# MoE expert tiles of 32 tokens in place of 64, and TensorE's tile program per ring slot in two bodies with nested counted loops

## What was changed

Both layers take tiles of 32 tokens. By the unchanged code, `GRP` becomes 4, so `gate_up` has 32 matmuls of 256 columns in four column groups, `down` has 16 of 256 columns, `x_T` has 2 transposes and `h_T` one. A unit's output is stored by four DMAs and not two. The pieces in which a partition's weights are read become 4 KB long and not 8 KB. The programs of TensorE's further units change form: one body for the first unit of an expert, one body for all others in two nested loops.

```diff
-TILES = (64, 64)
+TILES = (32, 32)
...
                     unit(slot, prev_slot, prev_use)
+                    if TILES[l] == 32:
+                        with pe.If(n > 0):
+                            with pe.Fori(0, (MAXJ[l] + 1) // 3) as o:
+                                with pe.If(o * 3 < n):
+                                    with pe.Fori(0, 3) as j:
+                                        with pe.If(o * 3 + j < n):
+                                            unit(slot, slot, use)
+                        return
                     with pe.If(n > 0):
                         unit(slot, slot, use)
                         with pe.If(n > 1):
```

## What the kernel has to compute

```python
def _grouped_moe(h, router_w, router_b, w_gate, w_up, w_down):
    gates = _route(h, router_w, router_b).astype(h.dtype)
    y = jnp.zeros_like(h)
    for e in range(N_EXPERTS):                       # 16
        act = jax.nn.silu(h @ w_gate[e]) * (h @ w_up[e])   # 1024 -> 512, twice
        y = y + gates[:, e:e + 1] * (act @ w_down[e])      # 512 -> 1024
    return y
...
# layer 0: 512 tokens (context and latent); layer 1: the 256 latent tokens
```

## Where the time went without the edit

| what | value |
|---|---|
| measured time, median of 3 | 1152.81 us (1151.6 to 1155.58) |
| profiled execution: time, span | 1151.52 us, 1149.9 us |
| TensorE matmul busy | 920.6 us (80%) |
| TensorE weight load busy | 369.7 us (32%) |
| VectorE, ScalarE, GpSimd busy | 423.7, 192.7, 112.1 us |
| L878 (`gate_up`) instructions | 1280, first at 358.2, last at 1112.0 us |
| L890 (`down`) instructions | 640, first at 379.3, last at 1120.9 us |
| 480 to 520 us (layer 0's experts) | PE busy 40.00 of 40 us, DMA share 0.59, 210 GB/s |
| 520 to 560 us | PE busy 40.00 of 40 us, DMA share 0.84, 334 GB/s |
| 560 to 600 us | PE busy 40.00 of 40 us, DMA share 1.00, 407 GB/s |
| 600 to 640 us (end of layer 0's experts) | PE busy 34.15 of 40 us, DMA share 1.02, 427 GB/s |
| 850 to 900 us (start of layer 1's experts) | PE busy 33.89 of 50 us, DMA share 0.54, 200 GB/s |
| 950 to 1000 us | PE busy 47.36 of 50 us, DMA share 1.01, 420 GB/s |
| 1000 to 1050 us | PE busy 39.95 of 50 us, DMA share 1.01, 421 GB/s |
| gate, up, down loads | 32 of each, 2048 KB each |

### Its profile

The page is one execution under the profiler, slowest core; times in us unless marked ns, Lnnn a source line. Parts: engine busy times, 40 slices in busy tenths (PEclk is TensorE's granted clock), DMA queues, the critical chain, the costliest instruction groups (busy, mean ns, idle before and its releaser), DMA issues.

```text
span 1149.9 us, 11471 instructions
## 1 busy us (share of the span) xinstructions
PE 920.6 (80%) x3902; PEld 369.7 (32%) x3903; DVE 423.7 (37%) x862; ACT 192.7 (17%) x398; POOL 112.1 (10%) x191
## 2 busy tenths in 40 slices
PE   2799999779824889999998379898818999887880
PEld 2344334224411223333332134465312333222220
DVE  1189999947431111111111153684331112110113
ACT  3101001051300000000000152484200001000002
POOL 1000000120021101111110400000020111101001
PEclk9899999979956989999999779999858999998995
DMA  9988567498275899667999734502474889999954
GB/s 347 330 329 374 215 255 293 154 415 330 114 306 203 347 421 402 242 255 274 405 418 430 312 126 165 219 3 111 159 283 160 314 336 423 419 422 421 421 231 155
DMA packets 58717, 331.70 MB, mean 288 GB/s; under 512 B 5783, under 2 KB 14023, under 8 KB 29862
## 3 DMA queue, kind: packets, MB, share of 16 engines
q1 hardware_dynamic: 42272, 278.41, 60.3%
q0 software_dynamic: 15920, 52.18, 12.0%
q10 hardware_dynamic: 480, 0.51, 0.1%
HBM read 304.26 MB, written 26.90 MB: 288 GB/s over the span
## 4 chain that ended last, share of the span: by engine, by line
PE 44%; DMA 27%; issue 12%; DVE 10%; ACT 3%; POOL 1%; SPq 1%; DVEq 1%; POOLq 0%; ACTq 0%
DMA W<-in_moe_w_up 21%; PE bank L878 15%; PE bank L839 7%; PE bank L890 7%; PE bank L970 5%; DMA W<-in_w_mod 3%; PE bank L745 2%; DVE odd_sum L1095 2%; DVE P L1095 2%; PE bank L1002 2%; PE bank L1019 1%; PE bank L795 1%; DMA W<-xs_d,slot 1%; ACT W L710 1%; DMA P<-xs_d 1%
## 5 line engine op out<-in xcount | busy, mean ns | idle before, releaser
L878 PE MATMUL bank<-W,P 128*64 128x512 f32 x1280 | 308.5, 637 | 49.5 <-DMA W<-in_moe_w_up 30.5
L878 PEld LDWEIGHTS bank<-W,P 128*64 128x64 f32 x1280 | 95.0, 146 | 234.3 <-issue 229.1
L1223 DVE COPY P<-bank 128x512 f32<-128x512 f32 x42 | 29.1, 692 | 363.8 <-PE bank L745 363.8
L890 PE MATMUL bank<-W,P 128*64 128x512 f32 x640 | 146.1, 598 | 1.1 <-DVE P L1239 1.1
L795 PE MATMUL bank<-W 128*128 128x512 f32 x256 | 113.4, 602 | 1.6 <-DVE W L1076 1.6
L839 PE MATMUL bank<-W,P 128*128 128x512 f32 x192 | 85.4, 607 | 6.6 <-ACT P L617 5.9
L745 PE MATMUL bank<-small,P 128*128 128x128 f32 x248 | 48.7, 307 | 46.9 <-DVE P L1229 43.5
L515 POOL DMA_DIRECT2D xs_d<-E x76 | 40.6, 536 | 467.7 <-ACT E L656 464.8
L1095 DVE SCALAR_TENSOR_TENSOR P<-vpad,par,P 128x512 f32 x104 | 77.6, 746 | 0.0
L1095 DVE SCALAR_TENSOR_TENSOR odd_sum<-vpad,par,odd_sum 128x512 f32<-128x512 f32 x104 | 77.6, 746 | 0.0
L650 ACT ACTIVATE P<-bank 128x256 f32<-128x256 f32 x40 | 15.4, 384 | 331.6 <-PE bank L878 331.6
(11 more groups left out here) (224 smaller groups left out, 692.8 us busy)
## 6 DMA issues: line engine op xcount, KB each, us to landing
W<-in_moe_w_gate SPq DMA_DIRECT2D x32, 2048.0 KB, 11.0
W<-in_moe_w_up SPq DMA_DIRECT2D x32, 2048.0 KB, 15.5
W<-in_moe_w_down SPq DMA_DIRECT2D x32, 2048.0 KB, 13.6
W<-in_w_mod SPq DMA_DIRECT2D x16, 2048.0 KB, 11.9
W<-in_w_mod SPq DMA_DIRECT2D x12, 1024.0 KB, 17.0
P<-xs_d POOLq DMA_DIRECT2D x44, 256.0 KB, 7.0
xs_d<-E POOLq DMA_DIRECT2D x76, 128.0 KB, 6.1
xs_d<-zrow POOLq DMA_DIRECT2D x1, 8704.0 KB, 46.7
```

What stands on the lines that cost most here:

```text
L878: last = nc.tensor.matmul(bank[0][TILES[l] * h:TILES[l] * (h + 1), 0:2 * F // g].rearrange("p (u f) -> p u f", u=2), xt[:, j, q, :], gu_w[ ...
L890: last = nc.tensor.matmul(bank[2][TILES[l] * h:TILES[l] * (h + 1), 0:D // g], ht[:, j, q, :], d_w[slot][:, n * q + j, h * D // g:(h + 1) * ...
L1223: V_.tensor_copy(XT[l].rearrange("p (j q t) -> p j q t", j=n, q=g), bank[4][:, 0:D // g].rearrange("p (j t q) -> p j q t", j=n, q=g)).then ...
```

## Forecast, written ahead of the run

TensorE was taken to bound layer 0's experts, weight loads layer 1's. Layer 0 units -13, empty rounds +8, layer 1 -8, smaller pieces +3 sum to -10 us: 1143 us, range 1118 to 1180.

## On the chip

The edit cost 2.5% of the run time.

The changed kernel takes 1183.46 us (median of four runs, 1180.91 to 1186.36); the kernel before, timed beside it, 1153.78 us. The ratio is 1.0246, 95% interval 1.0223 to 1.0269: slower by 2.5%, outside the range of 1118 to 1180 us. The profiled span is 1179.2 us.

What follows compares the result with a forecast made beforehand.

Steps and rivals of the forecast that it cites:

- about 0.5 us per expert: Nested loops: empty rounds with nothing on TensorE cost this much per expert, giving back 8 us.
- The adverse case: In layer 0, short instructions at 72 ns and branches costing 1 us or more per expert; about 1185 us; slower 0.30.
- the price and number of the units: Layer 0: 39 units of 32 tokens at 6.5 us each, 254 us, which is 13 us less than before.
- a floor: Short matmuls at L1002 take 72 ns, so a floor per instruction is near; 60 ns taken instead of 57.
- what layer 0 took before: Layer 0's experts before the change: some 23 units at 11.6 us, about 267 us.
- the limit that the weights set in layer 0: Layer 0: no more than some 30 us to win, where its idle DMA time is used up.
- layer 1: Layer 1, bound by weights: tail behind the last load halves and the first slot comes free sooner, 8 us less.
- the price of the smaller pieces: Weight pieces of 4 KB may cost the saturated loads 1%, 3 us.

## Afterwards

### Why the prediction was wrong

The forecast was 1143 us, 10 us faster; the kernel took 1183.46 us. The main cause is the empty rounds of the nested loops on TensorE. In layer 0 each of the 13 experts with further tiles leaves 4 to 6 rounds empty, and TensorE stood still for 3.3 to 5.3 us behind each, 59.0 us in all; the granted clock fell in the pauses, and the matmuls behind them took 26.6 us more. With the loop cut to exactly the rounds that have work ("exact rounds" below), and all else of the change kept, the kernel took 1116.48 us, 67 us less than the changed kernel and 3.4% less than the one before.

- **The step that failed: "about 0.5 us per expert" for empty rounds, 8 us in all.** This term of the sum was a guess with no row behind it. A round costs 0.74 us (four more empty rounds made each pause 2.96 us longer), 0.82 us in the mean over the changed kernel's 72, so in layer 0 the term was 59 us in place of 8. The price could not have been read from the trace before, whose counted loop is entered only behind three units, and no expert had more than three. But the count of rounds could have been worked out from the code, five outer rounds and three inner ones with mostly one piece of work, and a range to 1180 us was too narrow around a price that nothing had measured.
- **Not in the sum: the clock.** A pause of 5.12 us was followed by a `gate_up` of 5.68 us with the clock granted at 0.64, while the next unit had 1.00 and 3.59 us. That is nearly half as much again on top of the pauses (26.6 on 59.0 us). The Trainium skill says the same of TensorE: its page "TensorE: Matmul & The Clock Gate", Part 1, calls the throttled state the default, which activity releases. The trace agrees: 0.64 behind the pause, 1.00 in the next unit.
- **The adverse case had nearly the right time partly by luck, and half the reason.** It gave 1185 us from short instructions at 72 ns and branches of 1 us or more per expert; with the forecast's other terms its 312 us for layer 0 add up to about 1193 us. The instructions ran at 56 ns, better than the 60 ns of the forecast; the branches cost 4.5 us per expert that had further tiles.
- **Right: the price and number of the units.** Forecast were 6.5 us for a unit of 32 tokens and 39 units in layer 0. Measured were 6.08 us and 39. Four column groups of 256 columns run side by side at 56 ns an instruction, half of the 113 ns that four groups of 512 columns took in the kernel before, so no floor per instruction shows at this length. The forecast had read a floor from 72 ns for 128 columns, which it held against a quarter of the 113 ns; but those matmuls run in two groups of 64 columns, where 512 columns took 219 ns (7.02 us for 32), and a quarter of that is 55 ns.
- **Too low: what layer 0 took before.** The forecast set 254 us against 267 us, from 23 units at 11.6 us. It had 22 units and took 279.8 us, as slow first units and waits for weights lie in it too; so the shorter tile had more to win than 13 us.
- **Right: the limit that the weights set in layer 0.** At most some 30 us were said to be on offer there. With exact rounds the layer took 260.1 us against 279.8 before, 20 us less, and the loads came last from 505.9 us on.
- **Right by luck: layer 1.** Forecast were 8 us less, and 8.8 were measured. With exact rounds the layer took 239.8 us, 20 us less than before, and the pauses took back 11 of them. The wait behind the last load did shrink there, from 17.8 us (one `gate_up` and two `down`) to 12.1; but in the changed kernel the last three experts no longer waited for weights and left four pauses of 11.9 us in all on the critical path.
- **Too low: the price of the smaller pieces.** 1% was put down for reading weights in 4 KB pieces. The saturated stretches moved 409 GB/s in place of 421, 3% less, with tiles of 32, and 421 with the loops and tiles of 64. No run separates the pieces from the more numerous row stores that come with the same tile.

Was it the form of the program or the tile? The loops alone did not cost it: with tiles of 64 the same loops took 1150.48 us against 1155.35 us for the kernel before, since only four experts of layer 0 went through them and the weights ended the layer anyhow. Nor did the tile: tiles of 32 without empty rounds took 1116.48 us. The loss came with both: short tiles send 13 experts into the loops, and the pauses there are not hidden behind loads. Tiles of 32 with the program of the kernel before were not run.

### What to carry to other kernels

Count the rounds that a guarded loop makes with nothing to do, and price each one on the engine that binds: here 0.74 us for a loop step and a failed test. A loop with the data's own count, entered only when it is above zero, beat one with the greatest count and a test inside by 67 us. A pause on TensorE is paid twice if the clock falls in it. When two edits come as one, run them apart before judging either: here the tile size with a loop of exact rounds was worth 3.4%, and the loop first written for it ate that and 2.5% more.

### What the runs showed of the hardware that was not expected

An empty round cost 0.74 us whichever of two bodies it jumped over: with one register addition as the body four rounds added 2.97 us to a pause, with a unit's some hundred matmuls and as many weight loads 2.96 us. The Trainium skill, "Advanced Engine Details and Errata", section Control Flow Timing, gives about 108 ns for a compare-and-branch; an empty round has two, so by an estimate from that page about 0.2 us of the 0.74 would be branches, and no run here shows what the rest is. The Trainium skill's page "Runtime: NRT & Kernel Launch", section Instruction fetch mechanics, says that a taken branch whose target is outside the fetched window stalls for a fetch. The run with the short body does not show that as the price here, since its pauses are as long.

A pause of about two microseconds sometimes lowered TensorE's clock and sometimes did not. With tiles of 64 the `gate_up` behind a pause of 2.16 us had the clock granted at 0.81 and took 8.79 us; behind one of 1.84 us it had 1.00 and took 7.09. In layer 1 of the changed kernel the `gate_up` behind a pause of 2.57 us took 3.66 us, as at full clock.

GpSimd, with four stores for each unit, falls behind when TensorE runs without pauses. With exact rounds the last `down` of layer 1 ended at 1081.65 us, and the last rows were on their way only at 1090.44:

```profile
1079.74 1.91 PE bank L890 x32
...
1081.76 0.39 ACT E L656
...
1087.02 0.54 POOL W L536
...
1090.44 2.77 DMA xs_d<-P
```

From the last `down` to the end of the kernel it took 34.3 us there (1116.0 - 1081.65), 28.4 us in the kernel before (1149.9 - 1121.5) and 28.9 us in the changed kernel, which has the same four stores but pauses between its experts: some 6 us that the faster units turned into a new wait.
